# A mixture-of-experts layer on one core: one table load ahead of the expert loops, and one bound passed on

## The chip, the core and the metric

The kernel runs on one core of a Trainium2 chip. The metric is device time of one execution in microseconds (us); lower is better. A core has a matmul engine (TensorE, PE in the profile, with its weight loads as PEld), VectorE (DVE), ScalarE (ACT), GpSimd (POOL) and SyncE (SP), which here issues the large transfers. Each engine runs its own queue of instructions in order; they meet at semaphores.

## What is computed

One layer of a hybrid trunk over 1,152 tokens (128 of context, 1,024 latent) of width 1,024: modulation, a projection, gated linear attention and grouped-query attention, an output projection, and then a mixture of experts, top 4 of 32. The change touches the experts alone:

```python
logits = (tok @ w_router + b_router).astype(jnp.float32)
top_logit, top_e = lax.top_k(logits, TOP_K)
gate_w = jax.nn.softmax(top_logit, axis=-1)
...
gu = lax.ragged_dot(xs, w_gu, group_sizes) + b_gu[e_sorted]
g, u = gu[:, :EXPERT_FF], gu[:, EXPERT_FF:]
g = jnp.minimum(g, SWIGLU_LIMIT)
u = jnp.clip(u, -SWIGLU_LIMIT, SWIGLU_LIMIT)
act = (u + 1) * (g * jax.nn.sigmoid(SWIGLU_ALPHA * g))
out = lax.ragged_dot(act, w_down, group_sizes) + b_down[e_sorted]
```

## The kernel before

After the attention and the routing, the tokens of each expert stand in a list, and an expert's tokens are worked in units of 64. An expert has at least one unit; here there are 87 units for 32 experts. `tstart` holds the number of the first unit of each expert and `tlast` that of its last one, both in memory, since they depend on the routing. `bound` (L1338) and `last_unit` (L1344) read one of them into a register of the engine that asks, `expert_at` (L1341) reads which expert stands at a place of the order. The order of the experts alternates: at odd places stand the small ones, at even places the large ones, so that a loop pass handles a small one and then a large one.

Every engine walks the same experts in loops of its own. Expert 0 is written out, fifteen passes of a loop handle experts 1 and 2, 3 and 4, and so on, and expert 31 is written out again. For PE the walk is `expert_units`, for ACT and DVE `expert_units_dividing` (L1370). That one has two branches at run time: if the expert has several units (first unit below last unit) the body is run for the first, for those between and for the last; otherwise, in a second branch, once for its only unit, as first and last in one.

The weights are f32 and are multiplied as two bf16 parts. An expert has twelve chunks of 128 x 2048: 0 to 3 for the gate product, 4 to 7 for the up product, 8 to 11 for the down product. SP loads a chunk (L1423), ACT copies its high part (`hi`, L1667), DVE subtracts to get the low part (`lo`, L1863), and PE waits for the low part ahead of the chunk's twelve matmuls (`product`, L2112, matmuls at L2121). The high part of a chunk lies where the chunk two before it was, so ACT divides chunk c only after DVE has finished chunk c - 2. `chunks_to_divide` (L1396) sets who is divided when: in an expert's first unit its own chunks 10 and 11 and chunks 0 to 3 of the next expert, in its last unit chunks 4 to 9 of the next one; with a single unit all twelve fall into it.

In a unit j PE makes the gate products, turns the activation of unit j - 1 (L2105) and the gathered rows of unit j + 1 (L2099), makes the up products, and then the down products of unit j - 1. ACT takes the high part of the turned activation (L1714), the sigmoid of the gate bank (L1720), copies the turned rows (L1710) and scales the down result (L1725). DVE takes the low part of the activation (L1920), multiplies by the sigmoid (L1924), and finishes the up side (L1930, L1931). The divisions are spread between these by hand:

```python
if last:
    divide(2 if first else 1)
if not opening(j):
    act_hi(j - 1)
sigmoid(j)
...
divide(2)
```

ScalarE needs a table for the sigmoid. The program does not load it by hand: a load is put in automatically ahead of the first ScalarE operation of a branch, and again ahead of the sigmoid; in the program these rows are ACT_TABLE_LOAD, with the line of the operation behind them.

Of the kernel before, what the change touches and what calls it, by code (L numbers as in the profile page):

```python
# [36 lines left out]
def trunk_kernel(nc, t_in, t_out):  # L37
    F32, I32, U32 = mybir.dt.float32, mybir.dt.int32, mybir.dt.uint32
    ALU, ACT, AX = mybir.AluOpType, mybir.ActivationFunctionType, mybir.AxisListType
# [13 lines left out]
    NE = t_in["w_router"].shape[2]  # L53
# [36 lines left out]
    with ctx:  # L90
# [5 lines left out]
        def sem(name):  # L96
            if name not in sems:
                sems[name] = nc.alloc_semaphore(name=f"{name}_{stages[0]}")
            return sems[name]
# [61 lines left out]
        def sm(n, rows=P):  # L161

            so[0] += n
            assert so[0] <= 52736
            return ar(so[0] - n, n, rows)
# [111 lines left out]
        logit, brt, picked, pickedsum, place, expert, spare = (sm(NE) for _ in range(7))  # L277
# [18 lines left out]
        def wait(eng, sem_, value):  # L296

            eng.wait_ge(sem_, value)
            if not isinstance(value, int):
                eng.wait_ge(sem("ident_in"), 16)  # L300
# [1023 lines left out]
        def arrived(p, c):  # L1324
            return f"w_{('even', 'odd')[p]}{c}"
# [12 lines left out]
        def bound(eng, e):  # L1338
            return eng.value_load(tstart[0:1, ds(e, 1)], min_val=0, max_val=MAX_UNITS)
# [4 lines left out]
        def last_unit(eng, e):  # L1344
            return eng.value_load(tlast[0:1, ds(e, 1)], min_val=0, max_val=MAX_UNITS)

        def experts(eng, expert):


            expert(0, 0)  # L1350
            with eng.Fori(0, (NE - 2) // 2) as i:
                expert(i * 2 + 1, 1)
                expert(i * 2 + 2, 0)
            expert(NE - 1, 1)

        def final(e):
            return isinstance(e, int) and e == NE - 1
# [14 lines left out]
        def expert_units_dividing(eng, body):  # L1372


            def between(e, p, s1, last):
                with eng.If_lt(eng.to_reg(s1), last):
                    with eng.Fori(s1, last) as j:
                        body(e, p, j, False, None)

            def expert(e, p):  # L1380
                s = 0 if isinstance(e, int) and e == 0 else bound(eng, e)
                if final(e):
                    body(e, p, s, True, None)
                    between(e, p, s + 1, bound(eng, NE))
                    return
                last = last_unit(eng, e)
                with eng.If_lt(eng.to_reg(s), last):
                    body(e, p, s, True, None)
                    between(e, p, s + 1, last)
                    body(e, p, last, False, last + 1)  # L1390
                with eng.If_lt(eng.to_reg(last), s + 1):
                    body(e, p, s, True, s + 1)

            experts(eng, expert)

        def chunks_to_divide(e, p, first, last):  # L1396

# [15 lines left out]
        def high(e, p, c):  # L1413

            if isinstance(e, int) and e == 0 and c == 1:
                return ar(slot(1, CHUNKS - 2), 1024).bitcast(BF)
            return w_hi[p][c]

        with stage("") as block:
# [209 lines left out]
            def _(act):  # L1629
# [31 lines left out]
                def hi(e, p, c):  # L1661
                    if c >= 2:
                        act.wait_ge(sem(f"lo_made{c - 2}"), e + 1)
                    elif not opening(e) or e > 0:
                        act.wait_ge(sem(f"lo_made{c + 10}"), e)
                    wait(act, sem(arrived(p, c)), (e - p) * 8 + 16)
                    nc.scalar.activation(high(e, p, c), raw[p][c], ACT.Copy).then_inc(sem(f"hi_made{c}"), 1)  # L1667
# [61 lines left out]
                keep_x(0)  # L1729
                for c in range(6, 10):  # L1730
                    hi(0, 0, c)
                act.wait_ge(sem("tiles_known"), 3)

                def body(e, p, j, first, n):
# [29 lines left out]
                    divide(None)  # L1764

                expert_units_dividing(act, body)
                T = act.value_load(tstart[0:1, NE:NE + 1], min_val=0, max_val=MAX_UNITS)
                act_hi(T - 1)
# [7 lines left out]
            def _(dve):  # L1776
# [12 lines left out]
                def norm(g):  # L1789
                    _, scale, shift = mE[1 if isinstance(g, int) and g == 0 else 0]  # L1790
                    wait(dve, sem("x1_squared"), g + 1)
                    nc.vector.tensor_scalar(msq, ss, 1.0 / DM, EPS, ALU.mult, ALU.add).then_inc(sem("x1_mean"), 1)
                    wait(dve, sem("x1_rstd"), g + 1)
                    wait(dve, sem("h2_transposed"), g)
                    if isinstance(g, int) and g == LATE:
                        for i, done in enumerate(("h2_half_made", "h2_made")):
                            part = slice(i * H, (i + 1) * H)
                            own.link(nc.vector.scalar_tensor_tensor(h2[:, part], x1[:, part], rstd, scale[:, part], ALU.mult, ALU.mult))
                            nc.vector.tensor_tensor(h2[:, part], h2[:, part], shift[:, part], ALU.add).then_inc(sem(done), 1)
                        return  # L1800
                    own.link(nc.vector.scalar_tensor_tensor(h2, x1, rstd, scale, ALU.mult, ALU.mult))
                    nc.vector.tensor_tensor(h2, h2, shift, ALU.add).then_inc(sem("h2_made"), 1)
                    split(g)
# [136 lines left out]
                def body(e, p, j, first, n):  # L1940
# [16 lines left out]
                    divide(None)  # L1957

                expert_units_dividing(dve, body)
                T = dve.value_load(tstart[0:1, NE:NE + 1], min_val=0, max_val=MAX_UNITS)  # L1960
                act_lo(T - 1)
# [270 lines left out]
```

## Time and profile before

| what | value |
|---|---|
| median of three runs | 2624.65 us (2620.83 to 2624.91) |
| profiled execution, device time | 2624.58 us |
| profiled execution, span | 2622.9 us |
| PE busy | 2398.5 us, 91% of the span |
| DVE busy | 1548.6 us, 59% |
| ACT busy | 1337.6 us, 51% |
| mean granted clock of PE | 0.966 |

The span runs from the first to the last instruction of the program on the core; the 1.7 us between it and the device time lie around it. The experts take the time from about 940 us to 2567 us. In rows of the timeline a bracket tells how long the engine stood idle ahead of the row and what ended that; "issue" is idle time in which the engine waited for nothing that the profile shows. Operations on one engine overlap a little at their ends, and the ends of matmuls are modelled.

### The profile page before, as it was taken

The numbers are of one execution on the slowest core, as the hardware profiler recorded it, in microseconds if no ns is written. First come the engines' busy times: TensorE is split into PE (matmuls) and PEld (weight loads), VectorE is DVE, ScalarE is ACT, GpSimd is POOL, SyncE is SP. The second block draws the span as 40 slices with busy tenths as digits, with TensorE's granted clock in tenths as the row PEclk, the third lists the DMA queues.
The fourth block names the chain that finished last, engine by engine and source line by source line (L and its number), as shares of the span: only waits on it lengthen the run. The fifth ranks groups of instructions, "written<-read, shape, count | busy, mean of one in ns | idle before, by whom it ended". The sixth has DMA issues, their size and how long they took to land.

```text
span 2622.9 us, 55795 instructions
## 1 busy us (share of the span) xinstructions
PE 2398.5 (91%) x19131; PEld 1349.1 (51%) x19132; DVE 1548.6 (59%) x1837; ACT 1337.6 (51%) x1396; POOL 833.8 (32%) x946
## 2 busy tenths in 40 slices
PE   6999987799989969999998989899888999999991
PEld 3555554577755535554454545454444555555550
DVE  2222237566636675516437191857787777899975
ACT  1111144356632255416446181856787767888861
POOL 1222222500003353323333243334334443434322
PEclk9999989999999969999999999999999999999995
DMA  8000043420032286617547292969898888999974
GB/s 325 19 18 18 9 149 130 136 80 0 0 119 93 91 292 218 233 31 245 195 160 280 59 360 69 362 221 359 323 363 320 324 330 315 334 393 397 389 278 176
DMA packets 180296, 538.49 MB, mean 205 GB/s; under 512 B 20720, under 2 KB 37538, under 8 KB 180190
## 3 DMA queue, kind: packets, MB, share of 16 engines
q1 hardware_dynamic: 150668, 487.80, 49.2%
q0 software_dynamic: 26656, 46.85, 8.1%
q10 hardware_dynamic: 2916, 3.14, 0.3%
q8 instruction: 30, 0.49, 0.1%
q14 instruction: 26, 0.21, 0.0%
HBM read 493.12 MB, written 45.20 MB: 205 GB/s over the span
## 4 chain that ended last, share of the span: by engine, by line
PE 56%; DVE 7%; issue 4%; ACT 2%; DMA 1%; ACTq 0%; POOL 0%; DVEq 0%; POOLq 0%
PE psum L2121 45%; PE psum L2005 5%; DVE arena L1863 5%; PE psum L2110 2%; PE psum L2105 2%; PE psum L2099 1%; ACT arena L1667 1%; PE psum L2026 0%; DVE arena L1967 0%; DVE arena L1968 0%; PE psum L2014 0%; DVE arena L1981 0%; DVE arena L1930 0%; DMA arena<-expert_inputs,arena 0%; DVE arena L1920 0%
## 5 line engine op out<-in xcount | busy, mean ns | idle before, releaser
L2121 PE MATMUL psum<-arena 128*64 128x512 bf16 x12528 | 1421.0, 382 | 72.5 <-DVE arena L1863 37.0
L2121 PEld LDWEIGHTS psum<-arena 128*64 128x64 bf16 x12528 | 717.9, 111 | 727.1 <-DVE arena L1863 66.1
L1863 DVE TENSOR_TENSOR arena<-arena 128x2048 bf16<-128x2048 f32 x384 | 863.1, 2287 | 197.3 <-ACT arena L1667 197.2
L1667 ACT ACTIVATE arena<-arena 128x2048 bf16<-128x2048 f32 x384 | 722.6, 1904 | 104.5 <-DVE arena L1863 68.5
L1576 POOL DMA_INDIRECT expert_sums<-arena x90 | 186.1, 2068 | 635.9 <-issue 611.5
L560 PE MATMUL psum<-arena 128*128 128x512 f32 (+2 forms) x864 | 300.5, 506 | 1.1 <-ACT arena L416 1.1
L560 PEld LDWEIGHTS psum<-arena 128*128 128x128 f32 x864 | 151.7, 192 | 134.5 <-issue 129.8
L1920 DVE TENSOR_TENSOR arena<-psum,arena 128x512 bf16<-128x512 f32 x87 | 59.8, 688 | 228.1 <-ACT arena L1714 228.1
L1546 POOL DMA_INDIRECT arena<-expert_inputs,arena x88 | 108.4, 1231 | 193.5 <-PE psum L2099 173.0
L1725 ACT ACTIVATE arena<-psum,arena 128x512 f32<-128x512 f32 x87 | 59.2, 681 | 204.7 <-PE psum L2121 204.7
L1710 ACT ACTIVATE arena<-psum 128x1024 bf16<-128x1024 bf16 x87 | 88.3, 1015 | 139.6 <-issue 139.6
L2005 PE MATMUL psum<-arena 128*128 128x512 f32 x288 | 129.7, 605 | 1.4 <-DVE arena L1784 1.4
L1598 POOL COPY arena<-arena 128x2 int32<-128x2 int32 x86 | 130.0, 1512 | 0.4 <-DMA arena<-expert_lists 0.4
L1585 POOL DMA_DIRECT2D arena<-expert_lists x172 | 97.0, 578 | 92.5 <-issue 91.5
L1714 ACT ACTIVATE arena<-psum 128x512 bf16<-128x512 f32 x87 | 51.4, 591 | 140.2 <-PE psum L2105 139.8
L1930 DVE TENSOR_SCALAR arena<-psum 128x512 f32<-128x512 f32 x87 | 59.8, 687 | 94.4 <-PE psum L2121 93.8
L1131 ACT ACTIVATE arena<-psum 128x512 f32<-128x512 f32 x104 | 57.9, 595 | 97.8 <-PE psum L1261 97.8
L1261 PE MATMUL psum<-arena 128*128 128x128 f32 x640 | 91.3, 282 | 13.1 <-ACT arena L1131 8.2
L2110 PE MATMUL psum<-arena 128*64 128x512 bf16 x522 | 102.9, 390 | 0.4 <-ACT arena L1725 0.3
L1563 POOL COPY arena<-arena 128x6 f32<-128x6 f32 x90 | 73.9, 821 | 79.9 <-DMA expert_sums<-arena 79.8
L1160 DVE TENSOR_REDUCE arena<-psum 128x1 f32<-128x512 f32 (+1 forms) x96 | 54.7, 599 | 64.4 <-PE psum L1224 64.4
L1111 ACT ACTIVATE arena<-psum,arena 128x1280 f32<-128x1280 f32 x64 | 84.9, 1327 | 7.3 <-DVE arena L1164 1.7
(289 smaller groups left out, 2169.6 us busy)
## 6 DMA issues: line engine op xcount, KB each, us to landing
arena<-in_w_gu SPq DMA_DIRECT2D x256, 1024.0 KB, 15.7
arena<-in_w_down SPq DMA_DIRECT2D x128, 1024.0 KB, 11.8
arena<-in_w_ada SPq DMA_DIRECT2D x12, 2048.0 KB, 9.8
arena<-in_x_sample SPq DMA_DIRECT2D x16, 512.0 KB, 3.4
arena<-in_w_in SPq DMA_DIRECT2D x3, 2048.0 KB, 20.3
expert_sums<-arena SPq DMA_DIRECT2D x10, 512.0 KB, 6.6
expert_inputs<-arena SPq DMA_DIRECT2D x10, 512.0 KB, 2.8
x_after_mixing<-arena SPq DMA_DIRECT2D x9, 512.0 KB, 2.6
```

The lines of the kernel that those rows point to most:

```text
L560: last = nc.tensor.matmul(bank(bk, n, off), hT[b][:, j * P:(j + 1) * P], w_in[:, j, lo:lo + n], start=(j == 0), stop=(j == KT - 1))
L1261: last = nc.tensor.transpose(bank(t_bank(r - 1, i), P, at * P), pr[(r - 1) % 2][:, v * KEYS + k * P:v * KEYS + (k + 1) * P], ident)
L1546: pool.indirect_dma_start(out=xg, out_offset=None, in_=h2_d, in_offset=bass.IndirectOffsetOnAxis(ap=present.bitcast(U32)[:, 0:1], axis=0)) ...
L1576: pool.indirect_dma_start(out=moe_halves, out_offset=bass.IndirectOffsetOnAxis(ap=held.bitcast(U32)[:, 2 * DELAY:2 * DELAY + 1], axis=0), ...
L1585: pool.dma_start(listed[group(h), :], pairs[:, h, :]).then_inc(sem("listed_in"), 16)
L1598: nc.gpsimd.tensor_copy(present, listed).then_inc(sem("present_kept"), 1)
L1667: nc.scalar.activation(high(e, p, c), raw[p][c], ACT.Copy).then_inc(sem(f"hi_made{c}"), 1)
L1710: nc.scalar.activation(xT, bank(B_X).bitcast(BF), ACT.Copy).then_inc(sem("xT_made"), 1)
L1863: nc.vector.tensor_tensor(w_lo[p][c], raw[p][c], high(e, p, c), ALU.subtract).then_inc(sem(f"lo_made{c}"), 1)
L2005: last = nc.tensor.matmul(bank(a), mixT[b][:, j * P:(j + 1) * P], w_out[:, j, a * H:(a + 1) * H], start=(j == 0), stop=(j == KT - 1))
L2110: nc.tensor.matmul(bank(b)[group(g)], pickrow[:, (first + g) * UNIT:(first + g + 1) * UNIT], rows, start=True, stop=False)
L2121: last = nc.tensor.matmul(bank(b)[group(g)], parts[part][:, cols], w[:, kk, g * H:(g + 1) * H], start=False, stop=(k == KT - 1 and part == 1))
```

## The change

On ACT one table load with the sigmoid's set is written ahead of the expert loops; the automatic loads in the loops are then not put in. On ACT and DVE the walk over the experts hands the second expert of a loop pass its first unit as a register (the first expert's last unit plus one), where it was read from memory.

```diff
-            def expert(e, p):
-                s = 0 if isinstance(e, int) and e == 0 else bound(eng, e)
+            def expert(e, p, s=None):
+                if s is None:
+                    s = 0 if isinstance(e, int) and e == 0 else bound(eng, e)
...
                 with eng.If_lt(eng.to_reg(last), s + 1):
                     body(e, p, s, True, s + 1)
-
-            experts(eng, expert)
+                return last + 1
+
+            expert(0, 0)
+            with eng.Fori(0, (NE - 2) // 2) as i:
+                after = expert(i * 2 + 1, 1)
+                expert(i * 2 + 2, 0, after)
+            expert(NE - 1, 1)
...
                 for c in range(6, 10):
                     hi(0, 0, c)
+                nc.scalar.preload_act_table(ACT.Sigmoid)
                 act.wait_ge(sem("tiles_known"), 3)
```

ScalarE, the branch for a single unit in the first half of a loop pass (an odd expert), before; L1342 are the reads of the order, L1667 divisions, L1714 the high part of the activation, L1720 the sigmoid:

```order
L1342 ISA
L1342 TENSOR_LOAD arena
L1342 ISA x3
L1342 TENSOR_LOAD arena
L1342 ISA x2
L1663 REGISTER_ALU
L298 ISA
L1667 ACT_TABLE_LOAD
L1667 ACTIVATE arena<-arena 128x2048 x2
L1714 ACTIVATE arena<-psum 128x512
L1720 ACT_TABLE_LOAD
L1720 ACTIVATE arena<-psum 128x512
```

The same place now (the lines of the file have moved by six or seven):

```order
L1342 ISA
L1342 TENSOR_LOAD arena
L1342 ISA x3
L1342 TENSOR_LOAD arena
L1342 ISA x2
L1669 REGISTER_ALU
L298 ISA
L1673 ACTIVATE arena<-arena 128x2048 x2
L1720 ACTIVATE arena<-psum 128x512
L1726 ACTIVATE arena<-psum 128x512
```

Both table loads are gone, and the rest stands as it stood.

ScalarE, the entry of the second expert of a pass (an even one), in its branch for several units, before; L1339 reads the bound, L1345 the last unit:

```order
L1339 ISA
L1339 TENSOR_LOAD arena
L1339 ISA x2
L1345 ISA
L1345 TENSOR_LOAD arena
L1345 ISA x2
L1387 COMPARE_AND_BRANCH
L1342 ISA
L1342 TENSOR_LOAD arena
L1342 ISA x2
L1714 ACT_TABLE_LOAD
L1714 ACTIVATE arena<-psum 128x512
```

The same place now:

```order
L1345 ISA
L1345 TENSOR_LOAD arena
L1345 ISA x2
L1388 REGISTER_ALU
L1388 COMPARE_AND_BRANCH
L1342 ISA
L1342 TENSOR_LOAD arena
L1342 ISA x2
L1720 ACTIVATE arena<-psum 128x512
```

The read of the bound and the load ahead of L1714 are gone; an addition in a register has come. On DVE the same read is gone; the queues of PE, POOL and SP are as they were.

## Rows read from the trace of the kernel before

**Rows 1.** Page, part 1: busy us (share of the span), xinstructions.

```profile
PE 2398.5 (91%) x19131; PEld 1349.1 (51%) x19132; DVE 1548.6 (59%) x1837; ACT 1337.6 (51%) x1396; POOL 833.8 (32%) x946
```

**Rows 2.** Busy time by stretch: PE, PEld, DVE, ACT, POOL, clock, DMA share, GB/s.

```profile
1500.00:1600.00 100.00, 91.76 (x826) 47.97 (x824) 66.46 (x44) 62.38 (x48) 39.02 (x42) 0.98 0.78 278
...
2100.00:2200.00 100.00, 99.98 (x934) 54.34 (x930) 78.49 (x52) 73.05 (x57) 41.11 (x45) 1.00 0.90 331
```

**Rows 3.** Waits of PE from 970 to 2540 us: total us, times, longest.

```profile
PE psum L2121 <- DVE arena L1863: 37.0, 48, 1.5
PE psum L2121 <- DVE arena L1920: 27.4, 10, 3.3
```

**Rows 4.** Groups of ACT's instructions: table loads in the expert loops.

```profile
L1720 ACT ACT_TABLE_LOAD x32 | 41.1, 1283 | 0.6
L1714 ACT ACT_TABLE_LOAD x23 | 29.5, 1283 | 10.2 <-issue 10.2
...
L1667 ACT ACT_TABLE_LOAD x8 | 10.3, 1283 | 13.8 <-issue 13.8
```

**Rows 5.** Timeline of DVE in the pass at 1515 us: start, us, what.

```profile
1518.25 4.49 DVE L1863 TENSOR_TENSOR arena<-arena 128x2048 bf16<-128x2048 f32 x2 [0.51 <-ACT arena L1667]
1524.96 2.29 DVE L1863 TENSOR_TENSOR arena<-arena 128x2048 bf16<-128x2048 f32 x1 [2.22 <-ACT arena L1667]
...
1530.96 2.29 DVE L1863 TENSOR_TENSOR arena<-arena 128x2048 bf16<-128x2048 f32 x1 [0.22 <-ACT arena L1667]
...
1534.49 19.94 DVE L1863 TENSOR_TENSOR arena<-arena 128x2048 bf16<-128x2048 f32 x9
1554.35 0.69 DVE L1920 TENSOR_TENSOR arena<-psum,arena 128x512 bf16<-128x512 f32 x1
1556.24 0.69 DVE L1924 TENSOR_TENSOR arena<-psum,arena 128x512 f32<-128x512 f32 x1 [1.21 <-ACT arena L1720]
```

**Rows 6.** Timeline of PE in the same pass.

```profile
1522.55 5.35 PE L2121 MATMUL psum<-arena 128*64 128x512 bf16 x48
...
1536.84 1.49 PE L2121 MATMUL psum<-arena 128*64 128x512 bf16 x12 [1.48 <-DVE arena L1863]
...
1555.09 7.06 PE L2121 MATMUL psum<-arena 128*64 128x512 bf16 x48 [3.30 <-DVE arena L1920]
```

**Rows 7.** Timeline of ACT in the same pass.

```profile
1521.73 1.28 ACT L1667 ACT_TABLE_LOAD   x1 [1.71 <-issue]
1523.02 1.91 ACT L1667 ACTIVATE arena<-arena 128x2048 bf16<-128x2048 f32 x1
...
1527.23 1.28 ACT L1720 ACT_TABLE_LOAD   x1
...
1550.06 1.91 ACT L1667 ACTIVATE arena<-arena 128x2048 bf16<-128x2048 f32 x1 [0.29 <-DVE arena L1863]
1552.41 1.28 ACT L1714 ACT_TABLE_LOAD   x1 [0.44 <-issue]
1553.70 0.60 ACT L1714 ACTIVATE arena<-psum 128x512 bf16<-128x512 f32 x1
```

**Rows 8.** Register reads of ACT's sequencer: L1342 from 1519 to 1523, L1339 over all.

```profile
L1342 ACTq TENSOR_LOAD <-arena x2: 287/368/449, 1520.2 to 1521.0; - x2
...
L1339 ACTq TENSOR_LOAD <-arena x32: 448/453/483, 1025.4 to 2543.1; - x32
```

**Rows 9.** The one issue of L1423 between 1533 and 1534 us, and its landing.

```profile
L1423 SPq DMA_DIRECT2D arena<-in_w_down x1: 373/373/373, 1533.5 to 1533.5; - x1
...
DMA to landing us min/median/max: 10.6/10.6/10.6
```

**Rows 10.** PE with granted clock by stretch at 1403 us; timeline of PE at two passes.

```profile
1403.00:1411.00 8.00, 7.72 (x46) 0.62 1.03 410
...
1403.28 8.21 PE L2121 MATMUL psum<-arena 128*64 128x512 bf16 x48 [3.30 <-DVE arena L1920]
...
1253.37 5.37 PE L2121 MATMUL psum<-arena 128*64 128x512 bf16 x48 [3.30 <-DVE arena L1920]
```

## The prediction

> **What bounds the kernel now.** I read the page first, then busy time by stretch, then who waited for whom, and last the order of time of one stalled pass. By the page TensorE (PE) is busy 91% of the span [rows 1]. A mean hides where the rest lies, so the expert stage is cut into stretches of 100 us [rows 2]: from 2100 us on PE is busy for 99.9 of each 100, and nothing done for ScalarE (ACT) can help there, while each stretch from 1500 to 2100 is filled to about 91.7. The waits of PE in the expert stage say why [rows 3]: nearly all of it is waiting for VectorE (DVE), 48 times for the low part of a weight chunk (L1863, 37.0 us) and 10 times for the low part of the activation (L1920, 27.4 us). The 48 are six in each of eight places, and these are the experts with a single unit: there ScalarE's branch for "one unit only" begins with a division, so its table load stands under L1667, and eight loads do [rows 4].
>
> One such pass, from 1515 to 1575 us, tells the rest. Call the single-unit expert B, the one before it A, the next one C. In B's only unit ACT and DVE must divide chunks 10 and 11 of B and 0 to 9 of C. DVE's part is twelve subtractions of 2.29 us and four short operations of 0.69, some 30 us; PE's part is three groups of 48 matmuls at 5.35, 16 us, and small ones [rows 5, 6]. So in this stretch **the DVE queue sets the end**, and what counts is how late it starts and where it idles. It starts late: its pair of subtractions ends at 1518.25 + 4.49 = 1522.74, and the next starts at 1524.96, after 2.22 us of waiting for ACT. It idles once more, 0.22 us, ahead of 1530.96. From 1534.49 nine subtractions run without a gap for 19.94 us, to 1554.43, then L1920 at 1554.35 (starts lie some 0.08 us inside the recorded end before) [rows 5]. PE, which had waited 1.48 us for chunk 1 of C and less for others, waits its last 3.30 us for that L1920 and goes on at 1555.09 [rows 6].
>
> Why DVE started late is in ACT's rows [rows 7]: ACT stands 1.71 us in issue, loads a table from 1521.73 for 1.28 us, and divides chunk 10 from 1523.02. The 1.71 us are register reads of the sequencer: the last two stand between 1520.2 and 1521.5 [rows 8]. Behind the high part of the activation it loads again from 1527.23, and only then come the sigmoid and the division of chunk 0, for which DVE waits the 0.22 us.
>
> **The change, part by part.** The order of instructions shows that no load is left in the loops and one stands ahead of them. The trace has 32 + 23 + 8 = 63 loads of 1.283 us in the expert loops, 80.8 us of ACT time [rows 4]; of each, what matters is whether DVE waits for it.
>
> *First load of a single-unit expert.* Without it the division of chunk 10 follows the register reads. 1.29 us (1523.02 - 1521.73) is the most, 0 the least; the sequencer still has to hand over the division's waits, for which I leave 0.1 us, an estimate, so I take 1.2 us. DVE's idle 2.22 becomes about 1.0.
>
> *Second load.* The sigmoid and the division of chunk 0 behind it move up by both loads, 2.5 us, while DVE moves by 1.2; so DVE's 0.22 us goes, and the subtraction starts back to back, 0.08 us inside the end of the operation before. That is 0.3 us; bounds 0 and 0.3. Nothing else in the queue comes late instead: the division of chunk 1 needs DVE's subtraction of chunk 11, which is 1.2 us earlier too, and DVE's L1930 needs PE's up product, done at 1522.55 + 5.35 = 1527.9 [rows 6], before the subtraction ahead of L1930 even starts.
>
> *The two loads on entering C.* ACT's L1714 ends at 1553.70 + 0.60 = 1554.30 behind a load at 1552.41, and DVE's last subtraction at 1554.43 [rows 5, 7]: a tie. With DVE 1.5 us earlier and this load gone, ACT is done at 1552.41 - 1.5 + 0.6 = 1551.5 and DVE at 1552.9, so DVE's backlog covers ACT and the price is 0. The second one delays the sigmoid, for which DVE idles 1.21 us at 1556.24 [rows 5]. That matters only where PE comes early to the next L1920: of L1920's 27.4 us of waits, eight take 3.30, which leaves 1.0 us for two more [rows 3, 6]. I take 0.9 us; bounds 0 and 1.0.
>
> *The bound taken over.* Fifteen even-numbered experts lose one register read on ACT and one on DVE, 0.45 us of reading on ACT [rows 8]. Price 0: on entering C the ACT queue shows 0.44 us of issue [rows 7], which the tie just told covers, and DVE reads while its last subtraction runs. If that cover were gone it would be worth 0.44 us at the eight places, 3.5 us. The entry of a single-unit expert, where the reads do stand on the path, keeps all of them.
>
> *The load ahead of the loops.* It falls behind the divisions that open the first expert, where the first load stands now, and the queue up to it is the same. Price 0.
>
> *All other loads.* Eight passes with four loads each and the first one make 33; the other 30 lie where PE is full [rows 2]. Price 0.
>
> Sum: 8 x (1.2 + 0.3) + 0.9 = 12.9 us. The profiled execution took 2624.58 us (span 2622.9), 0.07 below the median of the three runs, so I predict 2624.6 - 12.9 = **2611.7 us**. Weights do not hold this back: chunk 9 of C is issued at 1533.5, lands 10.6 us later, at 1544.1, and is divided at 1550.06 [rows 7, 9]; 1.5 us of the 6 go.
>
> **A rule beside the row.** The load costs its record and nothing more: the division starts at 1523.02, 0.01 us after 1521.73 + 1.28, and L1714 at 1553.70, 0.01 us after 1552.41 + 1.28 [rows 7]. The Trainium skill, page "ScalarE: Activation LUTs", section "What ACT_TABLE_LOAD costs", states 1283 ns and a drain of about 1380 ns, 2.66 us for each switch of set; the first figure agrees with the trace, and no drain follows the load in these rows. By the page's total the first load alone would be worth DVE's whole wait of 2.22 us, and the result that of the first rival.
>
> **Rivals.**
> *The issue time goes too.* If part of the 1.71 us belongs to the load and not to the reads, the chain gains up to DVE's whole wait, since DVE is free at 1522.74: 8 x (2.22 + 0.3) + 0.9 = 21.1 us, 2603.5 us. Against it: the reads fill the gap up to 1521.5 [rows 8]. 5%.
>
> *The clock stays up.* After six of the eight 3.30 us waits the granted clock fell, to a mean of 0.62 of full speed in the stretch at 1403, and 48 matmuls took 8.21 us once and up to 7.06 in the others instead of 5.37 [rows 6, 10]: 2.84 + 5 x 1.69 = 11.3 us. If shorter stalls spare all these falls it is 2600.4 us. Against it: that last wait keeps its 3.3 us, because both of its ends move by 1.5. 4%.
>
> *No change.* If PE and not ACT sets the start of DVE's series, or something later holds PE, only the 0.9 us are left: 2623.7 us. For it: B's unit needs products that PE must make first. Against it: DVE's two idle times ahead of the nine subtractions both end with ACT [rows 5]. That the loads stay is part of this case; the order of instructions speaks against it. 8%.
>
> *Slower, by the clock.* The waits come at other moments, and if the clock fell at all eight for the whole of the 48 matmuls behind them, each would take 2 x 5.37, and 8 x 5.37 - 11.3 = 31.7 us are added to the sum: 2643.4 us. It decides where the falls cost more than (12.9 + 11.3 + 5.2) / 8 = 3.7 us a pass; the most seen is 2.84. 3%.
>
> **How the numbers follow.** 0.2% of the time, 5.2 us, is about what a measurement of this kernel can tell from no change. My forecast has 80%; around it falls of the clock may come or go by one or two of 1.7 us, and 1.5 us a pass may be 1.2 or 1.6: 2606 to 2617. The range 2603 to 2619 takes in the rival with the issue time and leaves out the other three, 15%. Faster: 0.80 + 0.05 + 0.04 = 0.89; the same: 0.08; slower: 0.03.
>
> **What would show it.** One table load in the expert stage instead of 63; DVE's wait at the start of a single-unit expert about 1.0 us, and no 0.22; the nine subtractions again 19.9 us; PE's wait for chunk 1 down from 1.48 to about 0.5, its last one still 3.3; ten waits for L1920 down to eight; from 2100 us on PE as full as now. The prediction is wrong if DVE's first wait is still near 2.2 (the gap was not the load's) or near 0 (the issue time went with it), or if it shrinks while PE's waits do not.

## The result, and the profile after

| | before | changed |
|---|---|---|
| median of 13 runs each | 2624.91 us (2620.13 to 2629.33) | 2615.51 us (2611.06 to 2619.69) |
| profiled execution, device time | 2624.58 us | 2618.07 us |
| its span | 2622.9 us | 2616.4 us |
| its mean granted clock | 0.966 | 0.963 |

The changed kernel is faster by 9.4 us: ratio 0.9965, 95% interval 0.9956 to 0.9974. The forecast was a gain of 12.9 us. The profile shows that the passes gain more than forecast, and that TensorE's clock takes a part of it back. The lines of the file have moved by six or seven: divisions stand in L1673, the low part of a chunk in L1870, the low part of the activation in L1927, PE's matmuls in L2128.

The loads first: the groups of ACT's instructions hold one table load for the expert stage, where there were 63 [rows 4].

```profile
L1738 ACT ACT_TABLE_LOAD x1 | 1.3, 1283 | 0.0
```

Then the waits of PE from 970 to 2540 us (engine and line waited for, us in total, times, longest):

```profile
PE psum L2128 <- DVE arena L1870: 28.7, 48, 0.7
PE psum L2128 <- DVE arena L1927: 26.4, 8, 3.3
```

Against [rows 3] the 48 waits for a chunk's low part lost 8.3 us and their longest fell from 1.5 to 0.7 us. The ten waits for the activation's low part have become eight, the eight long ones.

The pass of [rows 5], timeline of DVE (start, us, what; the bracket is the idle time ahead and what ended it):

```profile
1515.76 4.49 DVE L1870 TENSOR_TENSOR arena<-arena 128x2048 bf16<-128x2048 f32 x2 [0.51 <-ACT arena L1673]
1521.20 2.29 DVE L1870 TENSOR_TENSOR arena<-arena 128x2048 bf16<-128x2048 f32 x1 [0.95 <-ACT arena L1673]
...
1526.90 2.28 DVE L1870 TENSOR_TENSOR arena<-arena 128x2048 bf16<-128x2048 f32 x1
...
1530.42 19.93 DVE L1870 TENSOR_TENSOR arena<-arena 128x2048 bf16<-128x2048 f32 x9
1550.27 0.68 DVE L1927 TENSOR_TENSOR arena<-psum,arena 128x512 bf16<-128x512 f32 x1
```

The wait at the start is 0.95 us where it was 2.22; the bracket of 0.22 is gone; the nine subtractions take what they took. ACT in the same pass:

```profile
1519.26 3.71 ACT L1673 ACTIVATE arena<-arena 128x2048 bf16<-128x2048 f32 x2 [1.74 <-issue]
1522.88 0.58 ACT L1720 ACTIVATE arena<-psum 128x512 bf16<-128x512 f32 x1
1523.36 0.59 ACT L1726 ACTIVATE arena<-psum 128x512 f32<-128x512 f32 x1
```

The issue time was 1.71 us and is 1.74: the register reads stayed, the load behind them went [rows 7]. And PE, in this pass and behind others of the eight long waits:

```profile
1251.74 7.06 PE L2128 MATMUL psum<-arena 128*64 128x512 bf16 x48 [3.30 <-DVE arena L1927]
...
1400.87 8.12 PE L2128 MATMUL psum<-arena 128*64 128x512 bf16 x48 [3.30 <-DVE arena L1927]
...
1532.76 1.49 PE L2128 MATMUL psum<-arena 128*64 128x512 bf16 x12 [0.42 <-DVE arena L1870]
...
1551.01 8.15 PE L2128 MATMUL psum<-arena 128*64 128x512 bf16 x48 [3.30 <-DVE arena L1927]
...
1683.79 8.31 PE L2128 MATMUL psum<-arena 128*64 128x512 bf16 x48 [3.30 <-DVE arena L1927]
...
2022.04 8.15 PE L2128 MATMUL psum<-arena 128*64 128x512 bf16 x48 [3.30 <-DVE arena L1927]
```

PE waits 0.42 us for chunk 1 (1.48 before) and again 3.30 us at the end. What had not been forecast is the length of the row behind that wait: 48 matmuls take 8.15 us here and 7.06 in the pass of [rows 6], against 5.37 at full speed [rows 10].

**Pass by pass.** From the end of one long wait to the end of the next lies one round of the same work. The first took 1555.09 - 1403.28 = 151.81 us before, with 8.21 - 5.37 = 2.84 us of slow matmuls in it; after, it took 1551.01 - 1400.87 = 150.14, with 8.12 - 5.37 = 2.75. With the slow matmuls taken off that is 148.97 and 147.39: 1.58 us gained. The four other rounds that begin with a slow row in both traces give 1.59 to 1.63, and the stretch up to the first wait is 1253.37 - 1251.74 = 1.63 us shorter. In the two rounds where the clock had stayed up before, the gain is about 2.5 us. There PE waited once more before, in C, behind the long wait:

```profile
1271.65 5.37 PE L2121 MATMUL psum<-arena 128*64 128x512 bf16 x48 [0.46 <-DVE arena L1920]
```

Six gains of 1.6 and two of 2.5 make 14.6 us.

**The clock.** The eight rows of 48 matmuls behind the long waits, in order of time, took 5.37, 8.21, 7.06, 7.06, 7.06, 5.37, 6.79 and 7.06 us before, and 7.06, 8.12, 8.15, 8.31, 6.96, 8.13, 7.00 and 8.15 after. Above 5.37 each, that is 11.0 us before and 18.9 after. With the gain of the passes, 2624.58 - 14.6 + 7.9 = 2617.9 us; the profiled execution took 2618.07.

One execution could be chance, so the same is needed over all runs. Each gives its span and its mean granted clock; (1 - clock) x span is the time that the clock kept back, as if PE had been needed throughout. Parts of the program where PE is idle are in it too, so only differences between kernels count. The clock is recorded in steps of 0.001, which is 2.6 us in one run, and single runs of a kernel scatter by 2 to 3 us in the last column, so a difference of 1 or 2 us there says little. Means over the runs, those of the kernel before taken beside the first four experiments:

| kernel | time, us | clock | (1 - clock) x span, us | time less that, us |
|---|---|---|---|---|
| before (23 runs) | 2624.85 | 0.9666 | 87.6 | 2537.3 |
| changed (13 runs) | 2615.27 | 0.9644 | 93.1 | 2522.2 |

The changed kernel gains 15.1 us clock apart, and the clock gives back 5.5: 9.6 us are left of the means.

### The profile page after: what moved, and what is told of

The parts are those of the page before. It is cut to its first block, busy times and chain, and to the rows that moved or that the text cites. A ratio compares the mean times of both kernels' runs of the same rounds, so it can differ in the third digit from the quotient of the medians.

```text
span 2616.4 us, 55643 instructions
## 1 busy us (share of the span) xinstructions
PE 2401.2 (92%) x19131; PEld 1350.6 (52%) x19132; DVE 1546.7 (59%) x1837; ACT 1260.7 (48%) x1334; POOL 820.2 (31%) x946
## 4 chain that ended last, share of the span: by engine, by line
PE 55%; DVE 7%; issue 4%; ACTq 1%; ACT 1%; DMA 1%; POOL 0%; DVEq 0%; POOLq 0%
PE psum L2128 44%; DVE arena L1870 5%; PE psum L2012 5%; PE psum L2117 2%; PE psum L2112 2%; PE psum L2106 1%; ACT arena L1673 1%; PE psum L2033 0%; DVE arena L1974 0%; ACTq L1342 0%; DVE arena L1975 0%; PE psum L2021 0%; DVE arena L1988 0%; DVE arena L1927 0%; DMA arena<-expert_inputs,arena 0%
## 5 line engine op out<-in xcount | busy, mean ns | idle before, releaser
L2128 PE MATMUL psum<-arena 128*64 128x512 bf16 x12528 | 1428.4, 384 | 60.9 <-DVE arena L1870 28.7
L2128 PEld LDWEIGHTS psum<-arena 128*64 128x64 bf16 x12528 | 720.6, 111 | 717.9 <-DVE arena L1870 51.8
L1870 DVE TENSOR_TENSOR arena<-arena 128x2048 bf16<-128x2048 f32 x384 | 863.6, 2286 | 181.3 <-ACT arena L1673 181.3
L1673 ACT ACTIVATE arena<-arena 128x2048 bf16<-128x2048 f32 x384 | 721.9, 1906 | 128.6 <-DVE arena L1870 75.2
L560 PEld LDWEIGHTS psum<-arena 128*128 128x128 f32 x864 | 150.8, 190 | 133.8 <-issue 129.1
L1927 DVE TENSOR_TENSOR arena<-psum,arena 128x512 bf16<-128x512 f32 x87 | 59.7, 686 | 229.4 <-ACT arena L1720 229.4
L1552 POOL DMA_INDIRECT arena<-expert_inputs,arena x88 | 98.8, 1122 | 203.3 <-PE psum L2106 190.4
L1604 POOL COPY arena<-arena 128x2 int32<-128x2 int32 x86 | 137.7, 1601 | 0.4 <-DMA arena<-expert_lists 0.4
L1720 ACT ACTIVATE arena<-psum 128x512 bf16<-128x512 f32 x87 | 51.4, 591 | 174.1 <-PE psum L2112 174.0
L1261 PEld LDWEIGHTS psum<-arena 128*128 128x128 f32 x640 | 68.3, 141 | 37.5 <-ACT arena L1131 16.0
```

The lines of the kernel that those rows point to most:

```text
L560: last = nc.tensor.matmul(bank(bk, n, off), hT[b][:, j * P:(j + 1) * P], w_in[:, j, lo:lo + n], start=(j == 0), stop=(j == KT - 1))
L1261: last = nc.tensor.transpose(bank(t_bank(r - 1, i), P, at * P), pr[(r - 1) % 2][:, v * KEYS + k * P:v * KEYS + (k + 1) * P], ident)
L1552: pool.indirect_dma_start(out=xg, out_offset=None, in_=h2_d, in_offset=bass.IndirectOffsetOnAxis(ap=present.bitcast(U32)[:, 0:1], axis=0)) ...
L1604: nc.gpsimd.tensor_copy(present, listed).then_inc(sem("present_kept"), 1)
L1870: nc.vector.tensor_tensor(w_lo[p][c], raw[p][c], high(e, p, c), ALU.subtract).then_inc(sem(f"lo_made{c}"), 1)
L2128: last = nc.tensor.matmul(bank(b)[group(g)], parts[part][:, cols], w[:, kk, g * H:(g + 1) * H], start=False, stop=(k == KT - 1 and part == 1))
```

## The experiments

The theory: each table load that stands on the path of DVE's start costs its 1.28 us and no more; the bound passed on is worth nothing; what is lost goes to the clock, which falls in the long wait. The rivals: part of the gain is the bound's; the load costs more, or less, than its record; the clock's falls have nothing to do with the wait. The first four ran together (before: 2624.73 us, 23 runs), the last four too (before: 2626.17 us, 16 runs). The kernel before differs by 1.4 us between the two, and so much uncertainty lies in comparing one of the last four with the changed kernel's 13 runs. "Clock apart" is the last column of the table above.

**1. The load alone.** The kernel before with this one line:

```diff
+                nc.scalar.preload_act_table(ACT.Sigmoid)
                 act.wait_ge(sem("tiles_known"), 3)
```

> Only the table load ahead of the loops; every expert reads its bound as before. Theory (the loads are the whole gain): no loads left in the loops, the time of the changed kernel within 2 us, about 2615; VectorE's first wait in a single-unit expert about 1.0 us instead of 2.22, TensorE's wait for chunk 1 about 0.4 instead of 1.48. Rival (the register read taken away is worth something): up to 8 x 0.44 = 3.5 us slower than the changed kernel, about 2619.

Measured 2614.68 us (12 runs), ratio 0.9964 [0.9952, 0.9977]. Its waits of PE from 970 to 2540 us are those of the whole change:

```profile
PE psum L2122 <- DVE arena L1864: 28.9, 48, 0.7
PE psum L2122 <- DVE arena L1921: 26.4, 8, 3.3
```

The clock takes back as much too: 92.1 us kept back on the mean, and 14.0 us gained clock apart. This one line is the whole change in time.

**2. The bound alone.** The changed kernel without that line:

```diff
-                nc.scalar.preload_act_table(ACT.Sigmoid)
                 act.wait_ge(sem("tiles_known"), 3)
```

> Only the bound handed to the second expert of a pass; the automatic table loads stay, 63 in the expert loops. Theory (the read is covered by VectorE's backlog): the time of the kernel before within 2 us, VectorE's first wait 2.2 us and TensorE's 1.48 us for chunk 1 as before. Rival: 3.5 us faster than before.

Measured 2622.79 us (12 runs), 0.9995 [0.9984, 1.0005]: no change that can be told. The 63 loads are back, and PE's waits read as before:

```profile
PE psum L2127 <- DVE arena L1869: 37.0, 48, 1.5
PE psum L2127 <- DVE arena L1926: 27.1, 10, 3.3
```

The read did go, as ACT's timeline has it:

```profile
1548.16 1.28 ACT L1720 ACT_TABLE_LOAD   x1
```

The 0.44 us of issue ahead of this load on entering C [rows 7] no longer show. They stood beside DVE's backlog here, as the prediction had it, and are worth nothing in this pass. They are worth something in the two passes where the clock stays up. There DVE idled 1.21 us ahead of the multiplication by the sigmoid, and now idles 0.79, and PE's second wait is 0.32 us where it was 0.46:

```profile
1252.18 0.69 DVE L1930 TENSOR_TENSOR arena<-psum,arena 128x512 f32<-128x512 f32 x1 [0.79 <-ACT arena L1726]
```

```profile
1251.44 5.37 PE L2127 MATMUL psum<-arena 128*64 128x512 bf16 x48 [3.31 <-DVE arena L1926]
1269.30 5.37 PE L2127 MATMUL psum<-arena 128*64 128x512 bf16 x48 [0.32 <-DVE arena L1926]
```

From the end of the long wait to that row it is 1269.30 - 1251.44 = 17.86 us, against 1271.65 - 1253.37 = 18.28 before [rows 10]. The bound is worth 0.42 us at each of two places, too little for the time of the kernel to show.

**3. The reads later.** If the remaining 0.95 us of DVE's wait is ACT's register reads, moving two of them behind the sigmoid should take it away:

```diff
                 def body(e, p, j, first, n):
...
-                    following = expert_at(act, e + 1) if last else None
-                    own = expert_at(act, e) if first and not opening(j) else None
...
                     sigmoid(j)
+                    following = expert_at(act, e + 1) if last else None
+                    own = expert_at(act, e) if first and not opening(j) else None
```

> The changed kernel, and ScalarE reads the two places of the order behind the sigmoid of the unit instead of ahead of its first division. Theory (what is left of ScalarE's gap at the entry of a single-unit expert is its four register reads): without two of them the division of chunk 10 starts up to 1.3 us earlier, VectorE's wait of about 1.0 us there goes to about 0, TensorE goes on about 1.0 us earlier in each of eight passes: 8 us faster than the changed kernel, about 2607. Rival (the gap is something else, the end of a loop pass or a wait): no change against the changed kernel.

Measured 2606.89 us (5 runs), 0.9923 [0.9907, 0.9939], 8.6 us below the changed kernel's median. DVE runs on, three subtractions in one row, and waits only 0.25 us further down:

```profile
1511.99 6.70 DVE L1870 TENSOR_TENSOR arena<-arena 128x2048 bf16<-128x2048 f32 x3 [0.51 <-ACT arena L1673]
...
1518.94 0.69 DVE L1927 TENSOR_TENSOR arena<-psum,arena 128x512 bf16<-128x512 f32 x1 [0.25 <-ACT arena L1720]
```

So DVE's 2.22 us ahead of the change had two owners, the load with 1.27 and the reads with the rest. The reads alone are not worth 8.6 us, though. Of the 0.95 us, 0.25 come back, and from wait to wait, slow rows taken off, a round is 0.74 to 0.82 us shorter, some 6 us over eight passes (clock apart 4.0 us on the means). The rest is the clock: in this trace it stays up behind two of the eight waits of 3.30 us, and the eight rows stand 11.7 us above full speed instead of 18.9:

```profile
1253.24 5.37 PE L2128 MATMUL psum<-arena 128*64 128x512 bf16 x48 [3.30 <-DVE arena L1927]
1399.86 5.37 PE L2128 MATMUL psum<-arena 128*64 128x512 bf16 x48 [3.30 <-DVE arena L1927]
1546.47 8.17 PE L2128 MATMUL psum<-arena 128*64 128x512 bf16 x48 [3.30 <-DVE arena L1927]
```

The round between the last two is 146.61 us, where the changed kernel's was 147.39. That the time met the 2607 expected is luck in part.

**4. Chunks 8 and 9 later.** In a single-unit expert DVE divides ten chunks of the next one. This moves the last two of them into the next expert's first unit, behind every odd-numbered expert:

```diff
             if first:
+                if p == 0 and not opening(e):
+                    yield e, p, 8
+                    yield e, p, 9
...
-                for c in range(4, 10):
+                for c in range(4, 10 if p == 0 else 8):
```

> The changed kernel, and chunks 8 and 9 of an even expert are divided in that expert's own first unit instead of in the unit before it, so a single-unit expert has ten divisions instead of twelve. Theory (VectorE's series ends TensorE's last wait of 3.30 us, and that wait lets the clock fall): the wait goes, 8 x 3.3 = 26 us, and the falls of the clock behind it go too, 11 to 19 us more: about 2570 to 2578. Rival on the clock (the many short waits for chunks are enough for a fall): 26 us alone, about 2589. Rival on VectorE (eight divisions in the next unit, 18 us and four short operations, are more than the 17 us of a unit on TensorE): part of it comes back as waits for the low part of the activation, 2600 or more.

Measured 2601.65 us (4 runs), 0.991 [0.9893, 0.9928]; 2570 to 2578 was forecast, and that missed. It is the rival on VectorE, 2600 or more, that came true. DVE's series is two subtractions shorter, but the two come back where C has to be quick, and the low part of the activation is late there:

```profile
PE psum L2131 <- DVE arena L1873: 28.9, 48, 0.7
PE psum L2131 <- DVE arena L1930: 25.9, 16, 2.5
```

PE waits 16 times instead of eight, for the same 26 us: eight times 1.73 us behind the single-unit experts, four times 2.53 us from 2275 us on, where PE was full, and four times 1.0 us or less. The PE timeline shows something else:

```profile
1558.91 5.37 PE L2131 MATMUL psum<-arena 128*64 128x512 bf16 x48 [1.73 <-DVE arena L1930]
...
2275.46 7.06 PE L2131 MATMUL psum<-arena 128*64 128x512 bf16 x48 [2.53 <-DVE arena L1930]
```

Behind all eight waits of 1.73 us the 48 matmuls run at full speed; behind the four of 2.53 us two rows are slow, at 7.06 us. The runs' mean clock is 0.9708, and 76.0 us are kept back, against 93.1 in the changed kernel. Clock apart this kernel is no faster than the changed one, 2525.3 against 2522.2 us: all that it gains, it gains by the clock.

**5. The first load back.** The changed kernel with one load by hand in each single-unit expert, where the automatic one stood:

```diff
                 def body(e, p, j, first, n):
...
+                    if first and last and not opening(j):
+                        nc.scalar.preload_act_table(ACT.Sigmoid)
```

> The changed kernel with a table load by hand again at the head of ScalarE's work for a single-unit expert, and nowhere else in the loops. Theory (this load is the main term of the sum): VectorE's wait at that place back from 1.0 to 2.2 us, TensorE's wait for chunk 1 back from 0.42 to about 1.4, 8 x 1.2 = 10 us slower than the changed kernel, about 2625, granted clock apart. Rival (the second load carries the gain): no more than 3 us slower.

Measured 2623.49 us (10 runs), 0.9991 [0.9977, 1.0005]: 8.0 us above the changed kernel, 10.2 clock apart. ACT and DVE in the known pass:

```profile
1518.28 1.28 ACT L1752 ACT_TABLE_LOAD   x1 [1.50 <-issue]
1519.58 1.91 ACT L1673 ACTIVATE arena<-arena 128x2048 bf16<-128x2048 f32 x1
```

```profile
1521.52 2.29 DVE L1872 TENSOR_TENSOR arena<-arena 128x2048 bf16<-128x2048 f32 x1 [2.01 <-ACT arena L1673]
```

The load takes its 1.28 us, although the table is the one already in place, the division starts 0.02 us behind it, and DVE's wait is 2.01 us instead of 0.95. That is 1.06 us more and not 1.28, as the issue time ahead of the load is 1.50 us where it was 1.74. PE's waits for chunks are back at 37.6 us, 1.6 the longest. From wait to wait, slow rows taken off, the seven rounds are 1.01 to 1.34 us longer than in the changed kernel (from 1401.19 to 1551.33 it is 150.14 - 1.69 = 148.45 us against 147.39); clock apart it is 10.2 us over eight passes, 1.27 us a pass. Both are about the load's record, with nothing behind it.

**6. The other loads back.** The three other loads of the eight passes, by hand, without the first; the experts elsewhere get theirs back too, 54 loads in all:

```diff
+                    entering = first and not last and not opening(j)
...
                     if not opening(j):
+                        if entering:
+                            nc.scalar.preload_act_table(ACT.Sigmoid)
                         act_hi(j - 1)
+                    if entering or (first and last and not opening(j)):
+                        nc.scalar.preload_act_table(ACT.Sigmoid)
                     sigmoid(j)
```

> The changed kernel with the other loads back by hand: ahead of the sigmoid of a single-unit expert, and ahead of the high part of the activation and of the sigmoid in the first unit of every other expert. Theory: 0.3 us for each of eight passes from the first of these; on entering the next expert they tie with VectorE's backlog and are worth something only where TensorE comes early to its next wait, up to 0.9 us in a pass without a fall of the clock: 2 to 8 us slower than the changed kernel, 2618 to 2623; VectorE's wait at the start of a single-unit expert stays about 1.0. Rival (they are as dear as the first): 10 us or more.

Measured 2614.03 us (5 runs), 0.9958 [0.9943, 0.9972]: not slower than the changed kernel, where 2 to 8 us more were expected. Yet the waits that were forecast are there:

```profile
PE psum L2133 <- DVE arena L1875: 32.0, 48, 1.1
PE psum L2133 <- DVE arena L1932: 27.1, 10, 3.3
```

```profile
1520.99 2.29 DVE L1875 TENSOR_TENSOR arena<-arena 128x2048 bf16<-128x2048 f32 x1 [0.98 <-ACT arena L1673]
...
1526.99 2.29 DVE L1875 TENSOR_TENSOR arena<-arena 128x2048 bf16<-128x2048 f32 x1 [0.22 <-ACT arena L1673]
```

PE waits 4.0 us longer in all, the 0.22 us is back, and the waits for the activation are ten again. The clock pays for it: 83.6 us are kept back against 93.1, and in its trace the matmuls are slow behind six of the eight waits, not behind all, 9.6 us above full speed where it was 18.9. Clock apart these three loads cost 8.2 us on the means and, with the slow rows taken off, 5.3 in the two profiled executions, of which PE's waits name 4.0. So two kernels with the same eight long waits can differ in the clock by as much as these loads are worth; whether the moments of the waits do it is not shown.

**7. Chunk 9 and the reads later.** Experiment 3, and of experiment 4 chunk 9 alone (`yield e, p, 9`, and `10 if p == 0 else 9`).

> The changed kernel with the reads behind the sigmoid, as in reads_later, and chunk 9 alone, not 8 and 9, of an even expert divided in that expert's own first unit. Theory (each division moved is worth 2.2 us on VectorE): TensorE's last wait of a single-unit expert 3.30 - 2.2 = 1.1 us, the waits of 1.73 us in the next unit gone, those of 2.53 in the passes of two-unit experts about 0.3; against reads_later 8 x 2.2 = 18 us less, and up to 11 us more where the clock no longer falls: 2577 to 2588. Rival (the clock falls with a wait of 1.1 us as well): no faster than 2588.

Measured 2584.63 us (5 runs), 0.9845 [0.9827, 0.9862]: 41.5 us below the kernel before measured beside it, and faster than both kernels. Of the 32.3 us between its mean and the changed kernel's, 18.8 are the clock's (74.3 us kept back against 93.1) and 13.5 are left clock apart. PE, waits from 970 to 2540 us:

```profile
PE psum L2130 <- DVE arena L1872: 24.4, 40, 0.7
PE psum L2130 <- DVE arena L1929: 14.6, 21, 1.1
```

No wait is longer than 1.1 us, the 48 matmuls take 5.37 us behind every one of the 21, and in the stretch from 1500 us on (columns: from and to, us, PE, PEld, DVE, ACT, POOL busy, clock, DMA share, GB/s) PE fills 95.4 of 100 us at full clock, where it was 91.8 at 0.98 [rows 2]:

```profile
1500.00:1600.00 100.00, 95.41 (x880) 50.54 (x876) 60.12 (x42) 51.52 (x42) 35.15 (x42) 1.00 0.68 237
```

**8. The long wait filled.** The changed kernel, with eight 128 x 128 products into a bank that is free there, ahead of PE's long wait in the first unit of even-numbered experts; their result is used by nothing (the profile records two matmuls for each of these f32 products, 16 in all):

```diff
-                def down(j, p, e1):
+                def down(j, p, e1, fill=False):
...
+                    if fill:
+                        for _ in range(8):
+                            nc.tensor.matmul(bank(6, P), ident, ident, start=True, stop=True)
...
-                        down(j - 1, 1 - p if first else p, e if first else e + 1)
+                        down(j - 1, 1 - p if first else p, e if first else e + 1, first and p == 0)
```

> The changed kernel, and TensorE makes eight 128 x 128 f32 matmuls into a bank that nobody reads, some 2.2 us, ahead of its wait for the low part of the activation in the first unit of every even expert; their result is left unused. Theory (the idle 3.30 us let the clock fall): no fall of the clock behind the eight waits, 48 matmuls there 5.4 us instead of 7.0 to 8.3, 16 to 19 us back; the fill costs nothing in the eight passes and 2.2 us in each of seven others: about 2612 to 2616, and a higher mean granted clock. Rival (the many short waits before are the cause): the falls stay, 2628 or more.

Measured 2612.77 us (4 runs), 0.9953 [0.9934, 0.9971]. Its PE timeline:

```profile
1256.74 5.37 PE L2128 MATMUL psum<-arena 128*64 128x512 bf16 x48 [1.32 <-DVE arena L1927]
...
1404.11 5.37 PE L2128 MATMUL psum<-arena 128*64 128x512 bf16 x48 [1.32 <-DVE arena L1927]
...
1548.13 2.05 PE L2141 MATMUL psum<-arena 128*128 128x128 f32 x16
...
1551.51 5.37 PE L2128 MATMUL psum<-arena 128*64 128x512 bf16 x48 [1.32 <-DVE arena L1927]
...
2011.14 5.37 PE L2128 MATMUL psum<-arena 128*64 128x512 bf16 x48 [1.32 <-DVE arena L1927]
```

The idle time is down from 3.30 to 1.32 us, and the 48 matmuls take 5.37 us, here and behind all eight waits. The mean clock of the runs is 0.9715 against 0.9644. The many short waits ahead are still there, 48 with 29.3 us in all, so they are not the cause: the long idle time on PE is what lets the clock fall. The Trainium skill, page "TensorE: Matmul & The Clock Gate", section "Loop structure matters more than you think", states that the loop nest decides whether matmuls stay at the full clock, and that a long wait between them lets it drop. The trace agrees at all eight places: slow rows behind 3.30 us of idle time in the changed kernel, none behind 1.32 us here. The stretch right behind the wait in the changed kernel, without the fill (columns: from and to, us, PE busy, clock, DMA share, GB/s):

```profile
1550.00:1558.00 8.00, 6.99 (x40) 0.58 1.03 410
```

The clock granted there is 0.58 of full speed: most of the time the lower of the two levels, 1.2 instead of 2.4 GHz.

The fill also tells what the falls cost. From the first to the last of the eight waits the changed kernel takes 2022.04 - 1251.74 = 770.30 us and the filled one 2011.14 - 1256.74 = 754.40: 15.9 us less over seven rounds, for slow rows of 18.9 - 2.78 = 16.1 us in them. Slow matmuls are paid in full. That the whole kernel is only 2.7 us below the changed one is the price of the fill: it runs in all fifteen even-numbered experts, 15 x 2.05 = 30.8 us, and only eight have a wait to fill. The other seven lie where PE is full; there the filled kernel loses 5.0 us ahead of the first wait and 12.1 behind the last one.

## Why the prediction was right, and where its sum was off

**What sets the end, and the first load: right.** DVE's queue sets the end of a single-unit pass, and its late start was ACT's. The first load is worth 1.27 us of DVE's wait (2.22 to 0.95; 1.2 was taken), and experiment 5 brings 1.06 of it back. That is the main term, and it is shown, not only argued.

**The second load: right.** The 0.22 us is gone, and comes back with that load in experiment 6. The first two terms together were put at 1.5 us a pass and are 1.6.

**Entering C: the loads right, the bound missed.** The two short waits for L1920 are gone. Experiment 8 has such a round without any fall of the clock: 1404.11 - 1256.74 = 147.37 us, 2.54 less than the 149.91 from 1253.37 to 1403.28 before [rows 10]. Of that, 1.6 us belong to the first two terms and 0.9 to entering C, 1.8 us in the two passes. From the end of the long wait to the row that waited once more it was 18.28 us before, 17.86 in experiments 2 and 6, with these loads in place and the read of the bound gone, and it is 1421.48 - 1404.11 = 17.37 in experiment 8, where both are gone:

```profile
1421.48 5.35 PE L2128 MATMUL psum<-arena 128*64 128x512 bf16 x48
```

So the loads are worth 0.49 us a pass, 1.0 in two, where 0.9 was taken. The other 0.42 a pass, 0.8 in two, is the bound's, which the sum had at nothing: DVE's backlog covers the read ahead of L1714, but not the sigmoid behind it. (This counts the bound first; what the loads alone do in such a pass was not seen, as no pass of experiment 1 keeps the clock up.)

**The load ahead of the loops, all the other loads: nothing,** as priced (experiment 1; from 2100 us on PE is as full as it was).

**The clock: the step that failed.** The sum left it at zero, with falls that "may come or go by one or two of 1.7". In the profiled execution the clock falls behind all eight waits, and five of the eight rows behind them are slow nearly to the end. That is 7.9 us of 14.6 in the profiled pair and 5.5 of 15.1 on the mean of the runs. It is the rival "slower, by the clock" in part: the falls cost 18.9 / 8 = 2.4 us a pass where they cost 1.4 before, and 3.7 was the point from which that rival decides. What was read right was that the waits come at other moments; what was wrong was to let the falls that come and those that go cancel each other. Over the traces with eight waits of 3.30 us the slow rows add up to anything from 9.0 us (experiment 2) to 19 (experiment 1). So it is luck in part that the measured time lies only 3.8 us above the forecast: on the means the passes gained 15.1 - 12.9 = 2.2 us more than the sum had, and the clock took 5.5.

**The other rivals.** *The issue time goes too* is refuted: 1.74 us of issue are left, and 0.95 of the wait. The Trainium skill, page "ScalarE: Activation LUTs", section "What ACT_TABLE_LOAD costs", states a total of 2.66 us with the drain for each switch to a different set. By that total eight loads would be worth 21 us, an estimate; experiment 5 gives 10.2 clock apart. Its 1283 ns for the load itself is the record; no drain shows behind the loads here. The load of experiment 5 switches no set, and whether the automatic ones did, the traces do not show. *The clock stays up* is refuted: the 3.3 us wait stayed, as was said against it, and the falls grew. *No change* is refuted by experiment 1.

**What stays open.** Why a wait of the same 3.30 us is followed by 5.37, 7.06 or 8.15 us for the same row was not settled. The falls follow that wait (experiments 4, 7 and 8), and differ between kernels that all keep its 3.30 us (experiments 2, 3 and 6), but no run moved the moments of the waits alone. So why the change makes the clock fall more stays open too.

## What to carry to other kernels

An automatic table load inside a run-time branch is paid on every entry, and one load ahead of the loops takes all of them away; what that is worth is not their total (80.8 us here) but above all the few that stand on the path of the queue which sets the end (eight, at 1.28 us). After a change that leaves a long wait of PE in place, take the matmuls behind the wait into the sum: count how many are slow now, and ask what the sum is if all are. Once a stall is cut to its parts, look whether the work behind it can be dealt out differently: moving one chunk and two register reads gained over three times what the loads did, more than half of it by a clock that no longer fell. And a read that is covered where the clock falls may not be covered where it stays up: look at a pass of either kind.

## What the runs showed of the hardware

- The clock's falls follow one idle time on PE: behind all eight of 3.30 us in the changed kernel, behind two of four of 2.53 us, behind none of 1.73 us or less (experiments 4, 7 and 8). They took back 5.5 us of a gain of 15.1. A fill of PE for 2.05 us, by products that nobody uses, kept the clock up behind all eight waits.
- A table load takes its 1.28 us also where the same table is already in place (experiment 5: 1.0 to 1.3 us a pass with the slow rows taken off), and the next operation starts 0.01 to 0.02 us behind it.
- Two register reads moved off the head of ACT's queue were worth 0.74 to 0.82 us a pass, some 6 us in all; the time fell by 8.6 us, as the clock fell less too.
- One register read on entering an expert was worth 0.42 us in a pass where PE's clock stayed up and nothing in the others (experiment 2).
